# A diffusion-transformer layer on 8 cores: attention units of 256 queries, value products in the scores' row form

**Profile.** The page is one execution under the profiler, slowest core; times in us unless marked ns, Lnnn a source line. Parts: engine busy times, 40 slices in busy tenths (PEclk is TensorE's granted clock), DMA queues, the critical chain, the costliest instruction groups (busy, mean ns, idle before and its releaser), DMA issues.

```text
span 1402.4 us, 27989 instructions; the slowest of 8 cores (1399.2 to 1402.4 us)
## 1 busy us (share of the span) xinstructions
PE 1280.3 (91%) x10587; PEld 645.8 (46%) x10768; DVE 518.0 (37%) x883; ACT 798.4 (57%) x993; POOL 125.9 (9%) x187
## 2 busy tenths in 40 slices
PE   1566999989999999999999998999999999999997
PEld 1454454444444454444444443544444444444443
DVE  1477356555334333332211133762211112224443
ACT  4264888878999999999999931771111111111110
POOL 0000111111102111010000000210000000000000
PEclk9988999999999999999999999999999999999999
DMA  9952232420422034212253287772526413022331
GB/s 209 246 111 61 39 73 51 92 58 9 80 43 40 2 54 80 50 32 54 54 94 66 54 154 162 179 227 57 90 43 108 75 31 54 7 91 106 105 121 60
DMA packets 24181, 116.45 MB, mean 83 GB/s; under 512 B 3569, under 2 KB 3698, under 8 KB 19954
## 3 DMA queue, kind: packets, MB, share of 16 engines
q0 software_dynamic: 9072, 65.54, 26.7%
q1 hardware_dynamic: 14978, 49.11, 10.7%
HBM read 163.40 MB, written 16.78 MB: 128 GB/s over the span
## 4 chain that ended last, share of the span: by engine, by line
PE 75%; DMA 9%; DVE 5%; issue 5%; ACT 5%; POOL 0%; SPq 0%; ACTq 0%; DVEq 0%; POOLq 0%
PE PS L419 41%; PE PS L499 11%; PE PS L755 11%; PE PS L515 10%; DMA x_scratch<-SB 4%; DVE SB L913 3%; DMA SB<-w_kv 3%; ACT SB L872 3%; DMA SB<-w_mix 2%; DMA SB<-x 1%; PE PS L513 1%; DVE SB L924 1%; PE PS L483 0%; PE PS L618 0%; DVE SB L980 0%
## 5 line engine op out<-in xcount | busy, mean ns | idle before, releaser
L419 PE MATMUL PS<-SB 128*128 128x512 bf16 (+1 forms) x3161 | 726.4, 375 | 40.2 <-issue 13.8
L872 ACT ACTIVATE SB<-PS 128x1024 bf16<-128x1024 f32 x576 | 561.4, 1024 | 72.0 <-PE PS L499 66.8
L419 PEld LDWEIGHTS PS<-SB 128*128 128x128 bf16 x3328 | 306.0, 99 | 385.2 <-issue 92.3
L913 DVE TENSOR_TENSOR SB<-PS,SB 128x512 f32<-128x512 f32 (+2 forms) x294 | 194.4, 677 | 401.8 <-PE PS L419 250.3
L499 PE MATMUL PS<-SB 64*128 64x512 bf16 x1152 | 224.6, 388 | 6.6 <-ACT SB L872 4.2
L903 ACT ACTIVATE SB<-PS 128x512 f32<-128x512 f32 x88 | 52.4, 597 | 241.2 <-PE PS L419 237.2
L515 PE MATMUL PS<-SB 128*128 128x65 bf16 x4608 | 187.6, 193 | 0.4 <-ACT SB L872 0.4
L515 PEld LDWEIGHTS PS<-SB 128*128 128x128 bf16 x4608 | 159.5, 97 | 51.8 <-issue 50.9
L913 DVE TENSOR_TENSOR SB<-SB 128x512 bf16<-128x512 f32 (+4 forms) x211 | 145.6, 698 | 50.5 <-POOL SB L1233 23.6
L755 PE MATMUL PS<-SB 128*128 128x512 bf16 x690 | 151.4, 379 | 1.8 <-DVE SB L913 1.0
L921 DVE SCALAR_TENSOR_TENSOR SB<-SB,PS 128x512 f32<-128x512 f32 x64 | 44.0, 688 | 192.2 <-PE PS L419 189.0
(11 more groups left out here) (66 smaller groups left out, 342.8 us busy)
## 6 DMA issues: line engine op xcount, KB each, us to landing
SB<-w_mix POOLq DMA_DIRECT2D x32, 896.0 KB, 9.4
SB<-x SPq DMA_DIRECT2D x32, 512.0 KB, 9.0
SB<-w_ada POOLq DMA_DIRECT2D x12, 1024.0 KB, 10.1
SB<-w_gu POOLq DMA_DIRECT2D x11, 1024.0 KB, 9.8
x_scratch<-SB SPq DMA_DIRECT2D x16, 512.0 KB, 6.5
SB<-x_scratch SPq DMA_DIRECT2D x16, 512.0 KB, 3.3
out<-SB SPq DMA_DIRECT2D x16, 512.0 KB, 2.6
SB<-w_dn POOLq DMA_DIRECT2D x2, 2048.0 KB, 21.2
```

What stands on the lines that cost most here:

```text
L419: ins = h.matmul(out, lhsT=lhs(k), rhs=rhs(k), start=k == 0, stop=k == n - 1 and not more)
L872: h.activation(out=PT(n), in_=bank((n % 2) * 2, 2), func=AF.Exp, scale=1.0).then_inc(s["exp"], 1)
L913: return h.tensor_tensor(out=out, in0=a, in1=b, op=op)
```

**Timings so far.**

| | us |
|---|---|
| median of 3 runs (lowest, highest) | 1407.18 (1405.49, 1410.09) |
| the profiled execution's own time | 1403.9 |
| span of its slowest core (of all cores) | 1402.4 (1399.2 to 1402.4) |
| TensorE products busy | 1280.3 (91%) |
| TensorE weight loads busy | 645.8 (46%) |
| ScalarE busy | 798.4 (57%) |
| VectorE busy | 518.0 (37%) |
| GpSimd busy | 125.9 (9%) |
| mean granted clock of TensorE, by core | 0.984 to 0.986 |

**Computes.**

```python
# q (B, L, N_HEADS, HD); k, v (B, T, N_KV_HEADS, HD) -> (B, L, Q_W); T = 2304
def one_block(q_blk):
    s = jnp.einsum('bqkgd,btkd->bkgqt', q_blk, k).astype(jnp.float32) * scale
    p = jax.nn.softmax(s, axis=-1).astype(v.dtype)
    return jnp.einsum('bkgqt,btkd->bqkgd', p, v)
...
merged = g_attn * (attn @ w_attn_proj) + g_four * (fourier_mix(four) @ w_fourier_proj)
x = x + gt_m * (merged @ w_o)
x = x + gt_f * swiglu(modulate(rms_norm(x, g_norm_ffn), sh_f, sc_f), w_gate_up, w_down)
```

**Change tried.** A unit now has 256 queries of the same two heads, so there are 64 units of 9 steps, and a step covers two tiles of keys: the scores are four products of 64 rows and 256 columns (head and key tile), into the same two banks. The number of steps (576), the exponential and its shape stay. Each value product of 128 keys becomes two of 64 keys, one on the upper and one on the lower half of the rows, and the halves add to two accumulators, one bank per half (both heads in each). VectorE copies the first accumulator to SBUF, adds the second to it, and takes reciprocals and scales from SBUF; a bank is free once it has been copied or added. These reads stand ahead of the long read-outs in VectorE's order. A finished unit has 2 transposes in place of 4. The filler is given out in single products by a running account: 3.74 for each round, 2.5 more after a round whose filler left ScalarE something to read, 1.2 less for a short piece. In two rounds of every nine the value products follow the second scores in place of the first.

```diff
-NU = 32
-NB = NU * UB
-NSTEP = 2 * NB
+NU = 64
+NSTEP = NU * UB
+NB = NSTEP // 2
...
+FILL_RATE = 3.74
...
+def unit(u):
+
+    qb, i = divmod(u, 16)
+    return qb, 4 * (i // 8) + i % 4, (i % 8) // 4
+
+
+def q_ready(u):
+
+    qb, c, half = unit(u)
     if qb < 2:
-        return 8 * qb + (4 if c < 4 else 8)
-    return 16 + 4 * (qb - 1) + (0 if c < 4 else 8)
+        return 8 * qb + (c // 4) * 4 + 2 * half + 2
+    return 16 + 4 * (qb - 2) + (c // 4) * 8 + 2 * half + 2
+
+
+def last_products(u):
+
+    return (UB * (u + 1) + 1) // 2
 
 
 def av_steps(b):
 
 
-    u, j = divmod(b, UB)
-    if j == 0:
-        kts = [-3, -2, -1] if u else []
-    elif j == 1:
-        kts = []
-    elif j == 2:
-        kts = [0, 1, 2]
-    else:
-        kts = [2 * j - 3, 2 * j - 2]
-    return [u * NKT + kt for kt in kts]
+    j = b % UB
+    early = {0: (-3, -2, -1), 1: (), 6: ()}.get(j, (-3, -2))
+    other = {1: (-2,), 6: (-3, -2)}.get(j, ())
+    return [[2 * b + k for k in ks if 0 <= 2 * b + k < NSTEP] for ks in (early, other)]
+
+
+WHOLE = ("ac", "pq", "pp")
+SIZE = dict(q=8, f=8, ac=4, ar=8, pq=4, pp=4, m0=8, m1=8, m2=8, m3=4)
...
-    size = dict(q=2, f=2, ac=1, ar=2, pq=1, pp=1, m0=2, m1=2, m2=2, m3=1)
-    shorts = []
-    for u in range(NU):
-        shorts.append((UB * (u + 1) + 2, "turn", u))
+    for k, it in enumerate(longs):
+        if it[0] == "m1" and it[1] == 0:
+            longs[k] = it[:2] + (8 * UB + 4,)
+    shorts = [(last_products(u) + 1, "turn", u) for u in range(NU)]
     slots = [[] for _ in range(NB)]
     end = {}
-    bank = 0
-    cur, left = None, 0
+    free = {6: -1, 7: -1}
+    bank, cur, done, credit = 7, None, 0, 0.0
     for b in range(NB):
-        if left == 0:
-            cur = None
-            if longs and longs[0][2] <= b:
-                cur = longs.pop(0)
-            if cur:
-                left = size[cur[0]]
+        read = sum(it[0] in ("q", "pq", "m0", "m2") and it[3] == SIZE[it[0]] for it in (slots[b - 1] if b else ()))
+        credit = min(credit + FILL_RATE + 2.5 * read, 7.5)
...
+        while credit >= 1:
+            if cur is None:
+                if not longs or longs[0][2] > b or free[bank ^ 1] >= b or (slots[b] and any(x[0] + 2 <= b for x in shorts)):
+                    break
+                cur, done = longs.pop(0), 0
                 bank ^= 1
-        if cur:
-            n = size[cur[0]]
-            slots[b].append((cur[0], cur[1], n - left, n, 6 + bank))
-            left -= 1
-            if left == 0:
+            n = SIZE[cur[0]]
+            if cur[0] in WHOLE and credit < 3 and slots[b]:
+                if done == 0:
+                    longs.insert(0, cur)
+                    cur = None
+                    bank ^= 1
+                break
+            take = n if cur[0] in WHOLE else min(n - done, int(credit))
...
+            slots[b].append((cur[0], cur[1], done, done + take, bank))
+            done += take
+            credit -= take
...
+        ready = sorted((x for x in shorts if x[0] <= b), key=lambda x: (x[1] != "qt", x[1] == "turn" and b < x[0] + 2, x))
+        other = bank ^ 1
+
+        if ready and free[other] < b and ((cur is not None and SIZE[cur[0]] - done >= 3) or ready[0][0] + 1 < b or len(ready) > 1):
+            x = ready[0]
+            shorts.remove(x)
+            slots[b].append((x[1], x[2], 0, 1, other))
+            free[other] = b
+            end[x[1:]] = b
+            credit -= 1.2
...
+    avx = [sb(o, F32, (260,)) for o in (120, 125.75)]
+    rr = [sb(127 + i / 16, F32, (4,)) for i in range(2)]
+    att = [sb(122.25 + i / 2, BF16, (256,)) for i in range(2)]
...
         def qk(n):
-            u, kt = divmod(n, NKT)
-            qb, c = divmod(u, 8)
+            u, j = divmod(n, UB)
+            qb, c, half = unit(u)
             p, b0 = c // 4, (n % 2) * 2
-            for i in (3, q_ready(qb, c) - 1):
+            for i in (3, q_ready(u) - 1):
                 w.wait_ge(*q_turned(i))
             if n >= 2:
                 w.wait_ge(s["exp"], n - 1)
             else:
                 take(b0)
                 take(b0 + 1)
-            for hh in range(2):
-                ins = h.matmul(bank(b0 + hh), lhsT=kT[hh * 64:(hh + 1) * 64, p, kt * 128:kt * 128 + 128],
-                               rhs=qT[hh * 64:(hh + 1) * 64, qb, c, :], start=True, stop=True)
+            for a in range(2):
+                for hh in range(2):
+                    ins = h.matmul(bank(b0 + hh)[:, a * 256:a * 256 + 256],
+                                   lhsT=kT[hh * 64:(hh + 1) * 64, p, (2 * j + a) * 128:(2 * j + a) * 128 + 128],
+                                   rhs=qT[hh * 64:(hh + 1) * 64, qb, c, half * 256:half * 256 + 256], start=True, stop=True)
             ins.then_inc(s["qk"], 1)
 
         def av(n):
-            u, kt = divmod(n, NKT)
-            p = (u % 8) // 4
+            u, j = divmod(n, UB)
+            p = unit(u)[1] // 4
             w.wait_ge(s["exp"], n + 1)
-            w.wait_ge(s["ve"], kt // 2 + 1)
-            if kt == 0:
-                take(4)
-                take(5)
-            for hh in range(2):
-                if kt == 0:
-                    h.matmul(bank(4 + hh)[:, 0:260], lhsT=zeros, rhs=kT[:, 0, 0:260], start=True, stop=False)
-                for t in range(4):
-                    ins = h.matmul(bank(4 + hh)[:, t * 65:t * 65 + 65], lhsT=PT(n)[:, hh * 512 + t * 128:hh * 512 + t * 128 + 128],
-                                   rhs=V[:, kt, 2 * p + hh, 0:65], start=False, stop=kt == NKT - 1 and t == 3)
+            w.wait_ge(s["ve"], j + 1)
+            if j == 0:
+                for r_ in range(2):
+                    take(4 + r_)
+                    rows = slice(r_ * 64, r_ * 64 + 64)
+                    h.matmul(bank(4 + r_)[:, 0:260], lhsT=zeros[rows, :], rhs=kT[rows, 0, 0:260], start=True, stop=False)
+            for a in range(2):
+                for g in range(4):
+                    for r_ in range(2):
+                        rows, c0 = slice(r_ * 64, r_ * 64 + 64), (g // 2) * 512 + a * 256 + (g % 2) * 128
+                        ins = h.matmul(bank(4 + r_)[:, g * 65:g * 65 + 65], lhsT=PT(n)[rows, c0:c0 + 128],
+                                       rhs=V[rows, 2 * j + a, 2 * p + g // 2, 0:65], start=False,
+                                       stop=j == UB - 1 and a == 1 and g == 3)
             ins.then_inc(s["av"], 1)
-            if kt == NKT - 1:
-                for hh in range(2):
-                    leave(4 + hh, (s["ave"], u + 1))
-
-        def f_mm(i, b, part):
+            if j == UB - 1:
+                leave(4, (s["avc"], u + 1))
+                leave(5, (s["avs"], u + 1))
...
         def turn_values(u, b):
             w.wait_ge(s["ave"], u + 1)
             take(b)
-            for t in range(4):
+            for t in range(2):
                 ins = h.transpose(out=bank_bf(b)[:, t * 128:(t + 1) * 128], in_=att[u % 2][:, t * 128:(t + 1) * 128], identity=ident)
             ins.then_inc(s["turn"], 1)
...
-            for n in av_steps(b):
+            early, other = av_steps(b)
+            for n in early:
                 av(n)
             if 2 * b + 3 < NSTEP:
                 qk(2 * b + 3)
-            for kind, i, part, nparts, bk in SLOTS[b]:
-                fill(kind, i, part, nparts, bk)
-        for n in av_steps(NB):
+            for n in other:
+                av(n)
+            for kind, i, k0, k1, bk in SLOTS[b]:
+                fill(kind, i, k0, k1, bk)
+        for n in av_steps(NB)[0]:
...
+            qb, c, half = unit(u)
+            copy(attnT[qb][:, c, half * 256:half * 256 + 256], bank_bf(b)[:, 0:256]).then_inc(s["attn"], 1)
...
         def read_values(u):
-            sums, pairs = rr[u % 2].rearrange("p (h t) -> p h t", h=2), read_pairs()
-            w.wait_ge(s["av"], NKT * u + NKT)
+            xs, sums = avx[u % 2], rr[u % 2]
+            w.wait_ge(s["av"], UB * u + UB)
             if u >= 2:
                 w.wait_ge(s["ave"], u - 1)
                 w.wait_ge(s["turn"], u - 1)
-            h.reciprocal(out=sums, in_=pairs[:, :, :, 64]).then_inc(s["rp"], 1)
+            copy(xs, bank(4)[:, 0:260]).then_inc(s["avc"], 1)
+            w.wait_ge(s["avc"], u + 1)
+            tt(xs, xs, bank(5)[:, 0:260], ALU.add).then_inc(s["avs"], 1)
+            w.wait_ge(s["avs"], u + 1)
+            h.reciprocal(out=sums.rearrange("p (h t) -> p h t", h=2), in_=by_pair(xs)[:, :, :, 64]).then_inc(s["rp"], 1)
             w.wait_ge(s["rp"], u + 1)
-            tt(att[u % 2].rearrange("p (t h d) -> p h t d", t=4, h=2), pairs[:, :, :, 0:64],
-               sums.unsqueeze(3).to_broadcast([128, 2, 4, 64]), ALU.mult).then_inc(s["ave"], 1)
+            tt(att[u % 2].rearrange("p (t h d) -> p h t d", t=2, h=2), by_pair(xs)[:, :, :, 0:64],
+               sums.rearrange("p (h t) -> p h t", h=2).unsqueeze(3).to_broadcast([128, 2, 2, 64]), ALU.mult).then_inc(s["ave"], 1)
...
+                if kind in ("qt", "ch", "gx", "px", "turn"):
```

(160 more changed lines are left out.)

1 line of the change is left out of this document (removed).

**Estimate beforehand.** It took TensorE (639 of 670 us busy) and ScalarE's floor of some 600 us to bound the attention stage. Saving 63 us and adding 14 gave TensorE about 620, stage 636: 1407 - 34 = 1373 us, range 1348 to 1402.

**After the run.** Run time went up by 2.4%.

| | us | ratio to before, 95% interval |
|---|---|---|
| before | 1406.34 | |
| changed kernel | 1441.20 | 1.024 [1.0214, 1.0266] |

The account below looks back on a forecast made before the run.

Parts of the forecast that it names:

- every passage between products of 128 and of 64 rows: TensorE, attention rounds: about 0.11 us lost at each switch of product height; four a round become two, saving 63 us.
- 14 us for extra clearing, transposes and pairs: TensorE, attention stage: 2 ns a pair of value products plus extra clearing products and transposes, 0.05 us a round.
- The fear that short pairs might not hold the pace: Value products, attention stage: 65-column pairs, two loads and two products each, may not sustain one pair per 29 ns.
- two engines that close don't mesh perfectly, and VectorE's two added passes per unit may hold an accumulator now and then: Attention stage: allowance for imperfect overlap and held accumulators, putting the stage at 636 us against TensorE's about 620.
- The forecast's rule that nothing but ScalarE's 597 us stands behind TensorE: Attention stage: TensorE is ahead in the chain and ScalarE, busy 597 of 670 us, sets the floor, some 600.
- The strongest way to the other side: Value products: at 45 ns a pair, 0.25 us more a round, plus VectorE's chain, near 1418 us; slower 0.09.
- the main sum: Attention stage: 63 us saved and 14 added bring TensorE to about 620 us, stage 636, a gain of 34.

**Why the prediction was wrong.**

The forecast was 1373 us, a gain of 34; measured were 1441.2 us, a loss of 35.

**What the row form saves: nearly right.** The forecast read 0.11 us at every passage between products of 128 and of 64 rows, took two passages out of each of 288 rounds (63 us) and put back 14 us for extra clearing, transposes and pairs. A clean round went from 2.2 to 1.99 us, and TensorE's work in the attention stage from 651 to 605 us, 46 us in place of the forecast's 49. With the value products alone put back to 128 rows the work is 655 us. (The transposes, two a unit in place of four, stayed 128 in all and cost nothing extra.) The fear that short pairs might not hold the pace was unfounded: 16 pairs took 0.49 us.

**The step that failed: the 15 us added because "two engines that close don't mesh perfectly, and VectorE's two added passes per unit may hold an accumulator now and then".** The forecast kept the waits of the kernel before and added these 15 us. In the changed kernel TensorE's waits came to 84 us where they had been 23, and the time lost at half clock to 15 where it had been 3: 73 us more, not 15 (means of six cores). So the stage grew from 677 to 704 us, where it was to shrink by 34. The sum treated VectorE as an engine with spare time (247 of 670 us busy) and did not ask in which order it works.

**The main cause of the loss is that order.** The accumulators' reads had been moved ahead of the long reads of filler banks. They can't begin before the unit's last value products and take 1.8 us, and meanwhile a finished bank stands unread that TensorE's filler needs. So it was not an accumulator that was held, as the forecast feared, but a bank of the filler. In one place TensorE stood 1.89 us for it, and the granted clock of the 4 us behind was 0.57. With only these reads moved back to the end of a round, the kernel took 1413.3 us in place of 1441.2. The waits ahead of filler fell from 36 to 9 us and the time lost at half clock from 15 to 4, while the waits at scores and value products rose by 3 and 8. So 28 of the 35 us are the order. The same move gave 12 us with the filler plan of before and 19 us with that plan and products of 128 rows.

**Why the rest doesn't even come out ahead.** With the filler plan and the order of before the attention part of the change took 1411.0 us. It is a loss and a gain. Units of 256 with products of 128 rows took 1424.3 us, 18 us more than before: between 4 and 5 us more work, and 12 us more waits ahead of value products. The accumulators change hands 64 times and not 32, and each time they are copied and added: on core 1 the products that clear them wait 10.4 us for VectorE where they had waited 0.9. The row form takes 13 us off again, out of 50 us of saved work. The rest turns into waits for exponentials (14 us before scores become 27), waits at the value products, which have twice the instructions (14 become 26), waits ahead of filler (6 become 11) and half clock (4 become 9). The forecast's rule that nothing but ScalarE's 597 us stands behind TensorE missed this: the two engines wait for each other in turn, and ScalarE's exponentials idled 100.7 us behind the scores' products in the changed kernel while TensorE waited for exponentials too.

**The filler by ScalarE's load.** The forecast gave it no term. It costs 18 us when the accumulators are read first (1441.2 against 1423.2 with the old plan), and within the intervals nothing when they are read last (1413.3 against 1411.0). With the reads first the waits ahead of filler are the same with either plan (36 and 37 us) and those ahead of scores differ (33 against 26); that its bursts hurt where the banks are read late is argued, not shown.

**The strongest way to the other side** foresaw a loss, near 1418 us, for the wrong reason: pairs at 45 ns, where they took 31. Its sum was short as well: 0.25 us more and 0.22 us less in a round make 9 us, and with the 15 us that the main sum allowed for VectorE that is 1431 us. A better rival would have been a late reader of the filler's banks.

Open: what share of the stops amid value products is instruction fetch. Also the slowest core sets the time, and all four kernels with the row form have cores 12 to 17 us apart, those with units of 256 and 128 rows 7 to 11 us, the kernel before 3 us. What sets the cores apart was not isolated; it hides part of what the row form saves on the mean core.

**What to carry to other kernels.**

When two engines are nearly full, the third engine's program order is part of the critical path: before a read is moved forward, list what stands behind it and how long its own operands take to arrive. An instruction that waits for work in progress belongs behind the reads whose data are ready, even if what it frees looks more urgent. And work saved on the fullest engine is worth only what the next waits leave of it; here 50 us of saved products gave 3, 13 or 20 us, according to the rest of the schedule.

**What the runs showed of the hardware.**

Two products of 64 rows on the two halves of the array nearly keep the pace of one of 128 rows even at 65 columns: 32 in 0.49 us, 31 ns a pair, where products of 128 rows start 29 ns apart. And single pauses of TensorE in the middle of a nearly full stage can cost more than themselves: on the changed kernel's slowest core ten of 17 pauses of 1.9 us or more, as those at 435, 463 and 713 us, were followed by a stretch at half clock, 37 us in all of 700 us, and no stretch came without such a pause. The kernel before had no pause of that length there, and its clock stood at its full level from 148 to 843 us (core 0).
